# Relative bias rows: eight pairs of products and a store from 128 partitions, or one pair of products and a store from 8

## The chip, the cores and the metric

The kernel runs on one core of a Trainium2 chip. The core has five engines, which a profile calls PE (TensorE, the matrix products), DVE (VectorE), ACT (ScalarE), POOL (GpSimd) and SP (SyncE, which here only issues DMAs), and 16 DMA engines, which all issuing queues share. The metric is the time of one execution on the device in microseconds (us), lower is better. Times of several executions are given as a median.

## The reference, cut to what matters

The program is two transformer blocks in one launch, in float32, on 512 tokens and width 1024. The first block ends in a feed-forward part (1024 to 4096 and back, with a squared relu). The second block has 16 more tokens in front (528 in all) and two attention layers, both with a relative position bias:

```python
table = rel_table.astype(jnp.float32)                      # 32 buckets x 8 heads
bias = table[rel_bucket(pos[None, :] - pos[:, None])]      # one number for each head, query, key
```

The bias of a head depends only on the difference of the two positions. So for each head there is one row of 655 numbers, and the bias of a query is a window of 528 of them, shifted by one from query to query.

## The kernel before

All the matrix products of the first feed-forward part run through one pair of functions. Weights come in tiles ("units") of 128 x 1024 float32. SP loads a unit into one of two buffers (`w_raw`, line 401), ACT rounds it to a high part (`w_hi`, line 415), DVE computes the rest (`w_lo`, line 421), and PE makes three products for each of 8 slices (hi x hi, hi x lo, lo x hi, line 490): 24 products a unit. There are two buffers of each kind, addressed by turns. A unit's rounding on ACT waits for the load to land and for the unit two before it to be done on PE; the load of the unit two later waits for DVE's part (semaphore `w_split`).

The hidden width of 4096 is cut into two halves, and the order on PE is `up0`, `down0`, `up1`, `down1`. An `up` half has 16 groups of one unit, a `down` half 8 groups of two. ACT takes each group's result out of PSUM, and POOL adds those of `down` to the residual.

The bias rows are made between `down0` and `up1`. POOL has loaded a constant one-hot matrix `oh` (32 x 655) and the table `tab` (32 x 8) long before. PE then makes, for each of the 8 heads, a product whose stationary operand is that head's column of the table, repeated 128 times:

```python
lhs = tab[:, h:h + 1].to_broadcast([32, P])
pe.matmul(bank(b), lhs, oh[:, 0:512], start=True, stop=True)
pe.matmul(bank(b + 1)[:, 0:REL - 512], lhs, oh[:, 512:REL], start=True, stop=True)
```

So all 128 partitions hold the same row. A row of 655 does not fit one PSUM bank, hence two products a head. The heads take two pairs of banks by turns, so PE waits from the third head on for ACT, which copies the banks to `brow` (lines 1325 and 1326). ACT starts on them when POOL has added the last group of `down0`. After the eighth head POOL writes `brow` to a DRAM buffer `scratch` of shape (128, 8, 656) (line 1067), and later reads it back with a shift of one element a partition (`bias_back`, line 1081), which gives each query its window. POOL and ACT wait for the write (`bias_out`) only after `down1` and the norm behind it.

Of the kernel before, what the change touches and what calls it, by code (L numbers as in the profile page):

```python
# [9 lines left out]
ACT = mybir.ActivationFunctionType  # L10
AX_X = mybir.AxisListType.X
F32 = mybir.dt.float32
# [3 lines left out]
P = 128  # L16
# [27 lines left out]
QH = 8  # L44
FF2 = 2816
NF = FF2 // P
REL = 655
ROWL = 656
# [103 lines left out]
def two_block_program(nc, I, out):  # L152
    ctx = ExitStack()
    with ctx:
        sems = {}

        def sem(name):
            if name not in sems:
                sems[name] = ctx.enter_context(nc.semaphore(name))
            return sems[name]  # L160

        def at(name, shape, dt, addr):
            return nc.alloc_sbuf_tensor_at(name, shape, dt, offset=BASE + addr)
# [3 lines left out]
        def bank(b):  # L167
            return PS[:, b, :]
# [25 lines left out]
        F = A_F  # L194
# [43 lines left out]
        FL = at("ff_lo", [P, 16, S], F32R, F + 32768)  # L238

        MB = at("bias", [P, QH, T], F32, F)  # L240
        brow = at("bias_rows", [P, QH, ROWL], F32, F + 65536)
        oh = at("onehot", [32, REL], F32, F + 86528)
        tab = at("rel_table", [32, QH], F32, F + 89152)
        iq = at("idx_q", [P, 4, T], F32, F + 16896)
# [50 lines left out]
        scratch = nc.dram_tensor("bias_scratch", (P, QH, ROWL), F32, kind="Internal").ap()  # L295
# [90 lines left out]
        def acc_view(l, par, rows=P):  # L386

            a = acc_of(l, par)
            return a[0:rows, 0, :] if l.block1 else a[0:rows, :, 0:TH]
# [34 lines left out]
        def evac_loop(act, l, evac, after=None, link=None, per=0, first=0, between=None,  # L424
                      start=0, stop=None):


            def body(g, t, par, split=True, between=None):
                for j in range(l.upg):
                    if j == l.upg - 1:  # L430
                        act.wait_ge(sem("units_done"), unit_of(l, t, par, j) + 1)
                        evac(g, t, par)
                    if split or (par * l.upg + j) < 2 * l.upg - 2:
                        split_hi(act, l, t, par, j)
                    if between and j == l.upg - 1:
                        between(g)
                    if j == l.upg - 1 and after:
                        after(g, t, par)
            n = l.groups - (2 if l.last else 0) if stop is None else stop
            for g in range(first):  # L440
                body(g, g // 2, g % 2, between=between)
            pair_loop(act, link, max(first, start), n, body, per)
            if l.last and stop is None:
                for par in range(2):
                    body(n + par, n // 2, par, False)
# [61 lines left out]
        def tile_of(buf, g):  # L507

            return buf[:, bass.ds(g, 1), :].rearrange("p o n -> p (o n)")
# [16 lines left out]
        def norm_root(act, name, c0, eps):  # L526
            act.wait_ge(sem("norm_sum"), NORM[name][0] + 1)
            src = bank(6) if c0 else PS[:, 6:8, 0:TH]
            dst = rs[:, META:T] if c0 else halves(rs[:, :])
            act.activation(dst, src, ACT.Sqrt, scale=1.0 / D, bias=eps_col(eps)).then_inc(sem("norm_std"), 1)  # L530
# [115 lines left out]
        def resid_evac(act, name, l, gate=None):  # L646
            c0 = META if l.block1 else 0

            def evac(g, t, par):

                act.wait_ge(sem("added"), t * 2 + (ADDED[name] + par + 1))
                dst = et[par][:, c0:T] if l.block1 else halves(et[par][:, :])
                scale = 1.0 if gate is None else modc[:, bass.ds(g + gate, 1)]
                act.activation(dst, acc_view(l, par), ACT.Copy, scale=scale).then_inc(sem("evacuated"), 1)  # L654
            evac_loop(act, l, evac)
# [41 lines left out]
        def resid_add(pool, link, name, l, stats=None):  # L697


            c0 = META if l.block1 else 0  # L700
            if stats is not None:
                if stats:
                    pool.wait_ge(sem("norm_sum"), stats // KD)
                pool.wait_ge(sem("gn_sum"), 4)
                link(pool.memset(sacc[:, c0:T], 0.0))

            def body(g, t, par):
                evacuated(pool, l, t, par)
                apart(pool)
                r = R[:, bass.ds(g, 1), c0:T].rearrange("p o n -> p (o n)")  # L710
                e = et[par][:, c0:T]
                if stats is None:
                    pool.tensor_tensor(r, r, e, ALU.add).then_inc(sem("added"), 1)  # L713
                else:
                    link(pool.tensor_tensor(e, r, e, ALU.add))
                    squared = link.mark(pool.tensor_tensor(sqt[:, c0:T], e, e, ALU.mult))
                    pool.tensor_copy(r, e).then_inc(sem("added"), 1)
                    pool.wait_ge(link.sem, squared)
                    pool.tensor_tensor(sacc[:, c0:T], sacc[:, c0:T], sqt[:, c0:T], ALU.add).then_inc(
                        sem("sumsq_ready"), 1)  # L720
                    pool.wait_ge(sem("sumsq_ready"), t * 2 + (stats + par + 1))
            pair_loop(pool, link, 0, l.groups, body, 4 if stats is not None else 0)
# [24 lines left out]
        def step_at(s):  # L747

            return s - 5 if 0 <= s - 5 < len(STEPS_A) else None

        def expsA(n):
            return sum(4 if b == 0 else 2 for _, b in STEPS_A[:n + 1])
# [12 lines left out]
        def prA_of(n, i, hp):  # L765
            _, nq, nk, _ = TT[i]
            c = 144 if i == 0 else 0
            return prA[n % 2][hp][0:nq, c:c + nk]
# [203 lines left out]
        def _(pool):  # L972
# [90 lines left out]
            pool.dma_start(tab[:], I["rel_table_2"]).then_inc(sem("table_in"), 16)  # L1063
            resid_add(pool, link, "down0", L["down0"])

            pool.wait_ge(sem("bias_rows"), QH)
            pool.dma_start(scratch[:, :, 0:REL], brow[:, :, 0:REL]).then_inc(sem("bias_out"), 16)
            resid_add(pool, link, "down1", L["down1"], 8)

            pool.wait_ge(sem("norm_sum"), 2)  # L1070
# [57 lines left out]
        def _(act):  # L1128
# [179 lines left out]
            for half in range(2):  # L1308
                def relu(g, t, par, l=L[f"up{half}"], name=f"up{half}"):
                    act.wait_ge(sem(name + "_sq"), t * 2 + par + 1)  # L1310
                    act.activation(et[par][:, 0:S], acc_view(l, par), ACT.Relu).then_inc(sem("evacuated"), 1)  # L1311

                def sq_hi(g, t, par, name=f"up{half}"):
                    act.wait_ge(sem(name + "_sq"), t * 2 + par + 3)
                    act.activation(tile_of(FH, g), vt[par][:, 0:S], ACT.Copy).then_inc(sem(name + "_hi"), 1)
                evac_loop(act, L[f"up{half}"], relu, sq_hi)
                resid_evac(act, f"down{half}", L[f"down{half}"], 40)
                if half == 0:

                    act.wait_ge(sem("added"), ADDED["down0"] + KD + 2)  # L1320

                    for h in range(QH):
                        act.wait_ge(sem("bias_ps"), h + 1)
                        b = 4 + 2 * (h % 2)
                        act.activation(brow[:, h, 0:512], bank(b), ACT.Copy)
                        act.activation(brow[:, h, 512:REL], bank(b + 1)[:, 0:REL - 512], ACT.Copy).then_inc(
                            sem("bias_rows"), 1)
            norm_root(act, "n2", META, EPS1)
            gained_hi(act, "n3", attn_gain, HH, ("x_normed", 1))

# [97 lines left out]
            for s in range(SLOTS_A):  # L1428
                n = step_at(s)
# [188 lines left out]
            for t in range(NT):  # L1618
                b = 4 + 2 * (t % 2)
# [6 lines left out]
        def _(pe):  # L1626
# [22 lines left out]
            for p in range(PG):  # L1649
                n = min(P, NROWS - p * P)  # L1650
                b, c = (4, p * P) if p < 4 else (5, 0)
# [42 lines left out]
            for i in range(24):  # L1694
# [37 lines left out]
                if i >= 9 and (i - 9) % 4 == 0:  # L1732
# [5 lines left out]
                    if gg == 3:  # L1738
                        pe.wait_ge(sem("gn_std"), 3)
                    pe.matmul(bank(7), ones, (sacc if gg % 2 == 0 else vt[0])[:, 0:S], start=True,  # L1740
                              stop=True).then_inc(sem("gn_sum"), 1)
# [7 lines left out]
            products(pe, L["down0"], "up0_ready")  # L1749

            pe.wait_ge(sem("table_in"), 32)
            for h in range(QH):
                if h >= 2:
                    pe.wait_ge(sem("bias_rows"), h - 1)
                b = 4 + 2 * (h % 2)
                lhs = tab[:, h:h + 1].to_broadcast([32, P])
                pe.matmul(bank(b), lhs, oh[:, 0:512], start=True, stop=True)
                pe.matmul(bank(b + 1)[:, 0:REL - 512], lhs, oh[:, 512:REL], start=True, stop=True).then_inc(
                    sem("bias_ps"), 1)
            products(pe, L["up1"], None)  # L1760
            products(pe, L["down1"], "up1_ready")
            pe.wait_ge(sem("bias_rows"), QH)
            norm_sum(pe, "n2", META, 16)


# [152 lines left out]
            for g in range(5):  # L1918
                projectA(g)
                if g == 1:  # L1920
# [7 lines left out]
                    for t in range(5):  # L1928
                        n = META if t == 4 else P
                        last = pe.matmul(PS[0:n, 6, 136 + t:137 + t], sacc[:, t * P:t * P + n], ones[:, 0:1],  # L1930
                                         start=True, stop=True)
                    last.then_inc(sem("norm_sum"), 1)
            for s in range(SLOTS_A):
                n = step_at(s)
# [154 lines left out]
            for g in range(4):  # L2089
                project(g)  # L2090
                if g == 1:
# [5 lines left out]
                    for t in range(5):  # L2097
                        n = META if t == 4 else P
                        last = pe.matmul(PS[0:n, 6, 136 + t:137 + t], sacc[:, t * P:t * P + n], ones[:, 0:1],
                                         start=True, stop=True)  # L2100
# [603 lines left out]
```

## Time and profile before

| | |
|---|---|
| median of 3 runs | 2648.97 us (2642.8 to 2652.46) |
| the profiled execution | 2647.37 us |
| its span, first to last instruction | 2645.5 us |
| mean granted TensorE clock | 0.944 of full speed |
| instructions | 39964 |

The median is of executions without the profiler; the profiled execution is one more. A profile's times count from the first instruction. "Granted clock" is the share of TensorE's 2.4 GHz that it was given; 0.50 means 1.2 GHz.

### The profile page before, as it was taken

What the parts mean: (1) busy time and instruction counts of PE and PEld (TensorE: products, weight loads), DVE (VectorE), ACT (ScalarE), POOL (GpSimd) and SP (SyncE); (2) the same over time, 40 slices, a digit from 0 to 9 for tenths busy, and PEclk for the clock granted to TensorE, in tenths of its full rate; (3) what the DMA queues carried; (4) which work ended last, traced back from release to release, by engine and by line L of the source; (5) the groups of instructions that cost most, each with busy time, mean ns of one, the idle gap of its engine ahead of it and who ended that gap; (6) DMA issues with size and microseconds to landing.
All of it is one profiled execution on the core that took longest, in us unless ns stands there. A gap on an engine that the chain in (4) does not pass through costs nothing.

```text
span 2645.5 us, 39964 instructions
## 1 busy us (share of the span) xinstructions
PE 2453.2 (93%) x14683; PEld 2135.7 (81%) x14683; DVE 1371.2 (52%) x2002; ACT 1057.0 (40%) x1905; POOL 483.1 (18%) x416
## 2 busy tenths in 40 slices
PE   5899888999879999978998999999999989999998
PEld 4678766887757878857776999999978859999987
DVE  5886566423444314345773576663333344666631
ACT  5545554433423223222444433332355543333322
POOL 0000434611460000351012221210100001211200
PEclk8998889999989989978999999999999968999999
DMA  7463322332323333322210233333422211333232
GB/s 273 139 212 104 84 76 50 94 96 73 101 65 87 95 108 99 95 64 88 59 49 17 80 88 93 88 89 91 118 65 65 58 49 48 88 87 95 85 96 89
DMA packets 409222, 238.29 MB, mean 90 GB/s; under 512 B 11186, under 2 KB 400149, under 8 KB 409125
## 3 DMA queue, kind: packets, MB, share of 16 engines
q1 hardware_dynamic: 400325, 202.24, 27.4%
q0 software_dynamic: 8192, 32.59, 3.4%
q10 hardware_dynamic: 608, 2.16, 0.2%
q8 instruction: 62, 1.02, 0.2%
q14 instruction: 35, 0.29, 0.0%
HBM read 231.84 MB, written 4.98 MB: 90 GB/s over the span
## 4 chain that ended last, share of the span: by engine, by line
PE 78%; DVE 9%; ACT 5%; issue 4%; DMA 3%; POOL 2%; SPq 0%; POOLq 0%; DVEq 0%; ACTq 0%
PE PS L490 58%; PE PS L1989 5%; PE PS L1778 3%; DMA w_raw<-in_w_in_dram 1%; DVE ada_acc L636 1%; PE PS L1725 1%; PE PS L2025 1%; PE PS L2061 1%; PE PS L1793 1%; ACT w_hi L415 1%; PE PS L1857 1%; PE PS L2063 1%; DVE conv_acc L2187 1%; DVE z L2281 1%; PE PS L1893 1%
## 5 line engine op out<-in xcount | busy, mean ns | idle before, releaser
L421 DVE TENSOR_TENSOR w_lo<-w_raw,w_hi 128x1024 fp32r<-128x1024 f32 (+1 forms) x368 | 481.7, 1309 | 710.3 <-ACT w_hi L415 709.4
L490 PE MATMUL PS<-op_hi,w_hi 128*128 128x264 f32 (+2 forms) x2264 | 633.6, 330 | 32.8 <-DVE op_lo L568 10.9
L490 PE MATMUL PS<-op_lo,w_hi 128*128 128x264 f32 (+2 forms) x2264 | 630.1, 329 | 0.0
L490 PE MATMUL PS<-op_hi,w_lo 128*128 128x264 f32 (+2 forms) x2264 | 628.6, 328 | 0.0
L415 ACT ACTIVATE w_hi<-w_raw 128x1024 fp32r<-128x1024 f32 (+1 forms) x368 | 380.9, 1035 | 239.5 <-PE PS L490 206.7
L490 PEld LDWEIGHTS PS<-op_hi,w_hi 128*128 128x128 f32 (+1 forms) x2264 | 382.7, 189 | 85.3 <-issue 20.7
L490 PEld LDWEIGHTS PS<-op_hi,w_lo 128*128 128x128 f32 (+1 forms) x2264 | 381.6, 189 | 38.8 <-issue 1.3
L490 PEld LDWEIGHTS PS<-op_lo,w_hi 128*128 128x128 f32 (+1 forms) x2264 | 380.9, 189 | 37.8 <-issue 1.7
L490 PE MATMUL PS<-ff_hi,w_lo 128*128 128x512 f32 (+1 forms) x784 | 240.3, 343 | 0.0
L490 PE MATMUL PS<-ff_hi,w_hi 128*128 128x512 f32 (+1 forms) x784 | 239.9, 342 | 0.0
L490 PE MATMUL PS<-ff_lo,w_hi 128*128 128x512 f32 (+1 forms) x784 | 239.9, 342 | 0.0
L1472 ACT ACTIVATE ff_u<-PS 128x528 f32<-128x528 f32 x88 | 54.0, 613 | 332.5 <-PE PS L490 313.1
L622 POOL TENSOR_TENSOR ff_u<-ff_u,rstd 128x528 f32<-128x528 f32 x88 | 100.5, 1143 | 416.8 <-ACT ff_u L1472 388.5
L490 PEld LDWEIGHTS PS<-ff_lo,w_hi 128*128 128x128 f32 x784 | 135.6, 188 | 17.6
L490 PEld LDWEIGHTS PS<-ff_hi,w_hi 128*128 128x128 f32 x784 | 135.6, 188 | 17.5
L490 PEld LDWEIGHTS PS<-ff_hi,w_lo 128*128 128x128 f32 x784 | 135.4, 188 | 17.7
L688 POOL TENSOR_TENSOR sumsq<-sumsq,evac 128x528 f32<-128x528 f32 x21 | 29.0, 1381 | 516.7 <-ACT evac L669 516.7
L1778 PE MATMUL PS<-op_hi,w_hi 128*128 128x264 f32 (+1 forms) x272 | 62.5, 313 | 16.3 <-DVE op_lo L592 16.3
L2321 DVE TENSOR_TENSOR norm_v<-evac 128x512 f32<-128x512 f32 x32 | 22.2, 693 | 106.4 <-ACT evac L1311 106.4
L2510 DVE SCALAR_TENSOR_TENSOR ff_c<-ff_u,param_cols,ff_c 128x528 f32<-128x528 f32 x88 | 70.4, 800 | 12.6 <-DVE ff_c L2509 6.7
L713 POOL TENSOR_TENSOR resid<-resid,evac 128x512 f32 x16 | 20.7, 1292 | 295.4 <-ACT evac L654 295.4
L2509 DVE SCALAR_TENSOR_TENSOR ff_c<-ff_u,param_cols,ff_c 128x528 f32<-128x528 f32 x88 | 67.7, 770 | 12.6 <-DVE ff_c L2507 6.7
(455 smaller groups left out, 3923.2 us busy)
## 6 DMA issues: line engine op xcount, KB each, us to landing
w_raw<-in_w_up_dram SPq DMA_DIRECT2D x120, 512.0 KB, 3.8
w_raw<-in_w_in_dram SPq DMA_DIRECT2D x64, 512.0 KB, 4.0
w_raw<-in_w_down_dram SPq DMA_DIRECT2D x64, 512.0 KB, 3.9
w_ada<-in_w_ada_dram POOLq DMA_DIRECT2D x12, 2048.0 KB, 10.1
decay<-sums_scratch SPq DMA_DIRECT2D x16, 512.0 KB, 5.3
w_raw<-in_w_branch_ssd_dram SPq DMA_DIRECT2D x16, 512.0 KB, 3.9
w_raw<-in_w_in_a_dram SPq DMA_DIRECT2D x16, 512.0 KB, 3.9
w_raw<-in_w_kv_b_dram SPq DMA_DIRECT2D x16, 512.0 KB, 3.8
```

The source lines that it names most:

```text
L415: act.activation(whi[slot][:, 0:ks, :], wraw[slot][:, 0:ks, :], ACT.Copy).then_inc(sem("w_hi_ready"), 1)
L421: dve.tensor_tensor(wlo[slot][:, 0:ks, :], wraw[slot][:, 0:ks, :], whi[slot][:, 0:ks, :].bitcast(F32), ALU.subtract).then_inc(sem("w_split ...
L490: last = pe.matmul(a[0:l.cols, h, 0:cn], w[slot][:, k, 0:l.cols], x[:, kk, c0:c0 + cn], start=(j == 0 and k == 0 and w is whi and x is l.h ...
L622: pool.tensor_tensor(x, x, rs[0:L[name].cols, :], ALU.mult).then_inc(sem("scaled"), 1)
L636: ins = dve.scalar_tensor_tensor(acc[:], w[:, k, :], small[:, 8 + k:9 + k], acc[:], ALU.mult, ALU.add)
L688: pool.tensor_tensor(sacc[:, :], sacc[:, :], et[g % 2][:, :], ALU.add).then_inc(sem("sumsq_ready"), 1)
L1472: act.activation(halves(uu[par][:, 2:2 + T]), acc_view(l, par), ACT.Copy).then_inc(sem("evacuated"), 1)
L1725: last = pe.matmul(bank(1)[:, h * HDIM:(h + 1) * HDIM], mT[:, h, :], xdt[:, h * HDIM:(h + 1) * HDIM], start=True, stop=True)
L1778: last = pe.matmul(PS[0:rows, b + h, 0:TH], w[slot][:, k, 0:rows], x[:, k, h * TH:(h + 1) * TH], start=(k == 0 and w is whi and x is HH), ...
L1989: last = pe.matmul(PS[:, h, 0:TH], w[slot][:, k, :], x[:, k, h * TH:(h + 1) * TH], start=(k == 0 and w is whi and x is hi), stop=(k == KD ...
L2509: link(dve.scalar_tensor_tensor(c[:, :], u[:, 1:1 + T], w(1), c[:, :], ALU.mult, ALU.add))
L2510: dve.scalar_tensor_tensor(c[:, :], u[:, 0:T], w(0), c[:, :], ALU.mult, ALU.add).then_inc(sem("ff_conv"), 1)
```

## The change

The table itself becomes the stationary operand: 32 rows and 8 columns, one column a head. One pair of products gives the rows of all heads, on 8 partitions instead of 128. ACT copies the two banks once, 8 partitions high. The write to DRAM reads each of the 8 rows 128 times from its one partition, so `scratch` holds what it held before, and `bias_back` is as it was. The waits count one event instead of eight.

```diff
-        brow = at("bias_rows", [P, QH, ROWL], F32, F + 65536)
+        brow = at("bias_rows", [QH, ROWL], F32, F + 65536)
...
-            pool.wait_ge(sem("bias_rows"), QH)
-            pool.dma_start(scratch[:, :, 0:REL], brow[:, :, 0:REL]).then_inc(sem("bias_out"), 16)
+            pool.wait_ge(sem("bias_rows"), 1)
+            pool.dma_start(scratch.rearrange("p h n -> h p n")[:, :, 0:REL],
+                           brow[:, 0:REL].unsqueeze(1).to_broadcast([QH, P, REL])).then_inc(sem("bias_out"), 16)
...
                     act.wait_ge(sem("added"), ADDED["down0"] + KD + 2)
 
-                    for h in range(QH):
-                        act.wait_ge(sem("bias_ps"), h + 1)
-                        b = 4 + 2 * (h % 2)
-                        act.activation(brow[:, h, 0:512], bank(b), ACT.Copy)
-                        act.activation(brow[:, h, 512:REL], bank(b + 1)[:, 0:REL - 512], ACT.Copy).then_inc(
-                            sem("bias_rows"), 1)
+                    act.wait_ge(sem("bias_ps"), 1)
+                    act.activation(brow[:, 0:512], bank(4)[0:QH, :], ACT.Copy)
+                    act.activation(brow[:, 512:REL], bank(5)[0:QH, 0:REL - 512], ACT.Copy).then_inc(
+                        sem("bias_rows"), 1)
...
             pe.wait_ge(sem("table_in"), 32)
-            for h in range(QH):
-                if h >= 2:
-                    pe.wait_ge(sem("bias_rows"), h - 1)
-                b = 4 + 2 * (h % 2)
-                lhs = tab[:, h:h + 1].to_broadcast([32, P])
-                pe.matmul(bank(b), lhs, oh[:, 0:512], start=True, stop=True)
-                pe.matmul(bank(b + 1)[:, 0:REL - 512], lhs, oh[:, 512:REL], start=True, stop=True).then_inc(
-                    sem("bias_ps"), 1)
+            pe.matmul(bank(4)[0:QH, :], tab[:], oh[:, 0:512], start=True, stop=True)
+            pe.matmul(bank(5)[0:QH, 0:REL - 512], tab[:], oh[:, 512:REL], start=True, stop=True).then_inc(
+                sem("bias_ps"), 1)
             products(pe, L["up1"], None)
             products(pe, L["down1"], "up1_ready")
-            pe.wait_ge(sem("bias_rows"), QH)
+            pe.wait_ge(sem("bias_rows"), 1)
             norm_sum(pe, "n2", META, 16)
```

## Rows read from the trace of the kernel before

**Rows 1.** The page's first part: busy us, share of the span, instructions.
```profile
PE 2453.2 (93%) x14683; PEld 2135.7 (81%) x14683; DVE 1371.2 (52%) x2002; ACT 1057.0 (40%) x1905; POOL 483.1 (18%) x416
```

**Rows 2.** The page's fourth part, the chain that ended last, by engine.
```profile
PE 78%; DVE 9%; ACT 5%; issue 4%; DMA 3%; POOL 2%; SPq 0%; POOLq 0%; DVEq 0%; ACTq 0%
```

**Rows 3.** The same chain in order of time, 949 to 1005: start, us, what.
```profile
949.79 17.00 PE PS L490 x75
966.79 1.05 PE PS L1757 x2
967.84 0.24 PE PS L1758 x2
968.09 0.86 PE PS L1757 x2
...
983.01 0.48 PE PS L1758 x2
983.49 21.54 PE PS L490 x86
```

**Rows 4.** The chain over the whole span: the piece of `up1` and `down1`.
```profile
983.49 177.63 PE PS L490 x768
```

**Rows 5.** Stretches by time: us, busy by engine, granted clock, DMA share, GB/s.
```profile
983.40:986.50 3.10, 3.10 (x8) 2.49 (x8) 0.00 (x0) 0.78 (x2) 1.44 (x2) 0.50 0.14 54
986.50:990.00 3.50, 3.50 (x16) 2.82 (x15) 0.00 (x0) 0.00 (x0) 0.00 (x0) 1.00 1.02 403
```

**Rows 6.** Timeline 955 to 1000, DVE, ACT and POOL: start, us, engine, line, what.
```profile
968.67 1.57 DVE L421 TENSOR_TENSOR w_lo<-w_raw,w_hi 128x1024 fp32r<-128x1024 f32 x1 [4.96 <-ACT w_hi L415]
...
969.19 0.60 ACT L1325 ACTIVATE bias_rows<-PS 128x512 f32<-128x512 f32 x1 [0.55 <-PE PS L1758]
969.69 0.28 ACT L1326 ACTIVATE bias_rows<-PS 128x143 f32<-128x143 f32 x1
...
984.02 0.28 ACT L1326 ACTIVATE bias_rows<-PS 128x143 f32<-128x143 f32 x1
984.60 0.90 POOL L1067 DMA_DIRECT2D bias_scratch<-bias_rows  x1 [15.45 <-ACT bias_rows L1326]
```

**Rows 7.** Timeline of SP from 970 to 971, its one instruction.
```profile
970.43 0.37 SPq L401 DMA_DIRECT2D w_raw<-in_w_up_dram  x1
```

**Rows 8.** DMA issues of that stretch: KB each, us to landing.
```profile
w_raw<-in_w_up_dram SPq DMA_DIRECT2D x1, 512.0 KB, 4.1
```

**Rows 9.** The tile `w_raw` from 983 to 994: SP's one load.
```profile
L401 SPq DMA_DIRECT2D w_raw<-in_w_up_dram x1: 373/373/373, 993.8 to 993.8; - x1
```

**Rows 10.** DMA issues of the whole span: the bias write.
```profile
bias_scratch<-bias_rows POOLq DMA_DIRECT2D x1, 2620.0 KB, 8.9
```

**Rows 11.** Stretches: the load of `oh` (32 partitions) and the bias write.
```profile
775.60:775.90 0.30, 0.19 (x1) 0.00 (x0) 0.00 (x0) 0.07 (x1) 0.00 (x0) 0.50 1.15 279
985.90:992.80 6.90, 6.90 (x30) 5.55 (x29) 1.14 (x2) 2.03 (x3) 0.15 (x1) 0.95 0.98 389
```

**Rows 12.** DMA issues from 128 to 130: KB each, us to landing.
```profile
w_ada<-in_w_ada_dram POOLq DMA_DIRECT2D x1, 2048.0 KB, 8.8
w_raw<-in_w_in_dram SPq DMA_DIRECT2D x1, 512.0 KB, 9.2
```

**Rows 13.** The same from 1200 to 1203.
```profile
bias<-bias_scratch POOLq DMA_DIRECT2D x1, 2112.0 KB, 9.4
w_raw<-in_w_in_a_dram SPq DMA_DIRECT2D x1, 288.0 KB, 7.9
```

**Rows 14.** Timeline of POOL, 60 to 200.
```profile
128.25 0.88 POOL L985 DMA_DIRECT2D w_ada<-in_w_ada_dram  x1 [19.11 <-DVE ada_acc L636]
```

**Rows 15.** The chain from 125 to 150: a load and what it released.
```profile
129.27 9.21 DMA w_raw<-in_w_in_dram
138.47 0.02 issue
138.50 1.07 ACT w_hi L415
```

**Rows 16.** Timeline 138 to 141: PE goes on.
```profile
140.94 0.51 PE L490 MATMUL PS<-op_hi,w_hi 128*128 128x512 f32 x1 [0.38 <-DVE w_lo L421]
```

**Rows 17.** Timeline of POOL, 1195 to 1216: the read of the written buffer.
```profile
1200.08 0.96 POOL L1081 DMA_DIRECT2D bias<-bias_scratch  x1 [0.30 <-POOL sumsq L1075]
```

## The prediction

> **What bounds the kernel now.** I first read the page's busy shares [rows 1]: PE is busy 93% of the span, the next engine half of it. The chain of waits says the same: 78% of what set the end lies on PE, 3% on transfers [rows 2]. So time taken off PE comes off the end, unless something else is then late. Next I read that chain in order of time around the change [rows 3]. `down0`'s products end at 966.79, `up1`'s begin at 983.49, and everything between is the bias rows: 16.7 us in which PE does nothing for the main line. Third, the stretches by granted clock [rows 5]: the clock is still at 0.50, the 1.2 GHz level, when `up1` begins, and at 1.00 from 986.5.
>
> **What the change takes off PE.** One head costs 1.05 + 0.24 = 1.3 us at the full clock; later heads do the same at half clock, and the chain of the eight ends at 983.49 [rows 3]. After the change one such pair is left. Its moving side is as long as before (512 and 143 columns), so I cost it at the same 1.3 us although its stationary side is narrower; below that, at 0, it would give 1.3 us more. `up1` would begin at 966.8 + 1.3 = 968.1, that is 15.4 us earlier. Its first unit of weights is ready then, because its second one's `w_lo` is made by 968.67 + 1.57 = 970.24 [rows 6] and units come in order.
>
> The clock adds something. From 983.4 to 986.5 PE did 8 products at 0.50 [rows 5]. One product at full clock costs 177.63 us / 768 = 0.23 us [rows 4], so 8 cost 1.85 us instead of 3.1: 1.3 us. After the change PE goes from `down0` to `up1` with only 1.3 us of narrow products between, and I take the 1.3 us as gained (bound: 0). Together: 15.4 + 1.3 = 16.7 us off, if nothing else is late.
>
> **What moves.** ACT makes 2 copies instead of 16. They depend on the columns, so 0.60 and 0.28 us as before; they start at 969.19, when POOL has added the last group, and end at 969.97 [rows 6]. ACT is needed by `up1` only when its first unit ends, at 968.1 + 5.5 = 973.6 (24 products of 0.23 us), so the copies cost nothing; their cover is 3.6 us. The smaller buffer and the changed counts cost nothing, for no engine stands at those waits. POOL issued the write 984.60 - 984.30 = 0.3 us after the last copy [rows 6], so it will now issue it at 970.3 instead of 984.6. In POOL's own queue nothing stands behind it until `down1`. It is read back at 1200.08 [rows 17], so a write of any length below has landed by then.
>
> **Whom the earlier write meets.** Before, the write began at 984.6 and took 8.9 us, so it landed at 993.5 [rows 6, 10]. It met no load: SP had issued one at 970.43 that landed 4.1 us later, and the next at 993.8 [rows 7, 8, 9]. Now the write begins together with the load of 970.43, `up1`'s fourth unit, which does not move, since the `w_lo` that frees its buffer ends at 970.24 as before. What happens when a load starts into a transfer of POOL's is in the trace. POOL issued 2048 KB of `w_ada` at 128.25, landing 8.8 us later, at 137.05; the load issued at 129.27 took 9.2 us instead of 4, landing at 138.47 [rows 12, 14, 15]. The same at 1200: a read of 2112 KB that took 9.4 us, and a load of only 288 KB that took 7.9 [rows 13]. In both, the load lands about when POOL's transfer has landed; I take 1.4 us later. From there to PE it is 140.94 - 138.47 = 2.5 us, for `w_hi` and `w_lo` [rows 15, 16].
>
> Without a delay PE starts the fourth unit at 968.1 + 3 x 5.5 = 984.6. If the write takes d us from issue to landing, the unit can start at 970.3 + d + 1.4 + 2.5 = d + 974.2. PE stands still for d - 10.4 us. After such a stop the clock must come back once more; before, that cost 1.3 us, and after a longer one perhaps twice that, so I take 1.9. The change is thus d - 10.4 - 16.7 + 1.9 = d - 25.2 us where d is over 10.4, and -16.7 where it is not. Later loads queue behind this one and land a few us after it, and PE then has 5.5 us of work for each, so I count one stop.
>
> **How long the write takes.** The old one moved 2.683 MB at 389 GB/s out of 128 partitions, and filled the DMA engines (share 0.98) [rows 11]. No row shows a large transfer out of 8 partitions. Bounds: if the few partitions don't matter, 8.9 us, and 1.3 more for the load beside it (32 KB on each of 16 engines, at 389 / 16 = 24.3 GB/s an engine): d = 10.2, no stop. If a partition gives no more than in the old write, 389 / 128 = 3.0 GB/s, then 8 give 24.3 GB/s, and d = 110 + 2 = 112 us (the 2 us is what 8.9 has over the 6.9 us of moving). Between them stands the load of `oh`: same queue, same rows of 2620 bytes, 32 partitions, 279 GB/s for 0.3 us [rows 11], which is 8.7 GB/s a partition. 8 such partitions give 70 GB/s, so 38 + 2 = 40 us. That is the nearest row, but a burst so short, and of writes into the partitions, may flatter; I go one seventh of the way from 40 to 112 and take **d = 50 us** (an estimate; 54 to 56 GB/s).
>
> The Trainium skill, page "SBUF — State Buffer", section "Door 1: The DMA port swizzle", says that DMA rate depends on how many of SBUF's ports the partitions reach; by its table partitions 0 to 7 reach two, each good for about 27 GB/s. By that rule the write takes 2.683 MB / 54 GB/s = 50 us and 2 more, d = 52, and the sum would be +27 us instead of +25; by the row alone (d = 40) it is +15. It speaks against this change, and no trace here shows it.
>
> **The sum.** 50 - 25.2 = +24.8 us on the profiled execution's 2647.4: **2672 us**. The median of the runs is 1.6 us above that execution, which I leave out.
>
> **Rivals.** *The slow write starves no load* (the other side: faster). The two transfers that show the link [rows 12, 13] were fast ones that kept all the engines full. A write held up by its source leaves the engines idle much of the time, and load packets might slip in between. Then the load lands in time (it has until 982.1, 11.7 us after its issue), and the full 16.7 us are won: 2630.7 us. Against it: a DMA engine may have to finish one packet before the next, whoever holds it up. A write with d under 10.4 ends here too. Whatever happens, from d = 25.2 downward the change isn't slower.
>
> *Each of the 8 rows keeps one engine busy* (about as fast as before). Half of the 16 engines then do all of the write, at the 24.3 GB/s an engine of the old one: 195 GB/s, 13.8 + 2 us, and 1.3 for the load beside it, d = 17. PE stops 6.6 us, and the sum is 17 - 25.2 = -8.2: 2639 us. For it: the old rate is just what 16 busy engines gave, and nothing in the trace shows partitions to be a limit. Against it: it needs 24 GB/s out of one partition, against 3.0 and 8.7 in the rows. The page "DMA: Bandwidth & Descriptors" of the Trainium skill, section "Rules for kernel authors", says that an outermost dimension of 8 confines a transfer to 8 engines; by that rule alone this rival would be the result. It and the ports don't exclude each other.
>
> *The change does nothing to PE's line* is excluded by [rows 3]: six of the eight heads wait for banks and leave.
>
> **How the numbers follow.** Something under 0.5% (13 us) can't be told from no change here. Chances: the starved load with a slow write 0.50, no starved load 0.28, one engine a row 0.22. The first is slower by over 13 us from d = 38 on, which I give 0.45, with 0.05 below. The second is faster by 16.7 us: 0.28. The third is within the bound but for 0.02 beyond it. So faster 0.30, same 0.25, slower 0.45. The forecast is of the likeliest case, whose own range is 2660 (d = 38) to 2688 (d = 66). Since the cases that are not slower hold half the chance, the whole range must reach the second's 2630.7, less 4 us for the spread of runs: 2627 to 2688. What is left out is mostly d over 66, some 0.12, and a little below.
>
> **What would show it.** In the profile after: two bias products at 966.8 and `up1` from about 968.1 at clock 1.00; the write issued near 970.3, landing some 50 us later, at 50 to 70 GB/s; the load of 970.4 landing just behind it; a stop of PE near 984.6 of some 40 us that ends with a `w_lo`; then no other difference. I am wrong in size if the write's time is not 40 to 66 us, wrong in the link if the load lands within 12 us while the write still runs, and wrong in the gain if `up1` does not begin about 15 us earlier.

## The result, and the profile after

The change made the kernel slower: 2675.43 us (median of 5, 2667.97 to 2680.47) against 2648.97 (now of 5 executions, with the same median), a ratio of 1.0101 with a 95% interval of 1.0078 to 1.0124. That is +26.5 us; the forecast was 2672, or +24.8 on the profiled execution, in a range from 2627 to 2688.

The page's first part for the changed kernel, which answers to [rows 1]: busy us, share of the span, instructions.

```profile
span 2678.7 us, 39894 instructions
PE 2445.2 (91%) x14655; PEld 2132.5 (80%) x14655; DVE 1370.6 (51%) x2002; ACT 1051.7 (39%) x1891; POOL 483.3 (18%) x416
```

The change does what it says: 28 products and 14 copies are gone and PE is busy 8 us less. Yet the span grew, so PE now waits for something. The page's fourth part [rows 2] says for what: a load of the `up` weights stands at 2% among the lines.

```profile
PE 76%; DVE 9%; ACT 5%; DMA 4%; issue 4%; POOL 2%; SPq 0%; POOLq 0%; ACTq 0%; DVEq 0%
PE PS L490 56%; PE PS L1983 5%; PE PS L1772 3%; DMA w_raw<-in_w_up_dram 2%; DMA w_raw<-in_w_in_dram 1%; DVE ada_acc L636 1%; PE PS L1724 1%; PE PS L2019 1%; PE PS L2055 1%; PE PS L1787 1%; ACT w_hi L415 1%; PE PS L1851 1%; PE PS L2057 1%; DVE w_lo L421 1%; DVE conv_acc L2181 1%
```

The chain of the changed kernel in order of time, 949 to 1040 (start, us, what), where [rows 3] stood before:

```profile
948.78 18.81 PE PS L490 x83
967.59 0.95 PE PS L1751 x2
968.54 0.24 PE PS L1752 x2
968.78 5.80 PE PS L490 x24
...
977.67 49.50 DMA w_raw<-in_w_up_dram
...
1027.19 1.06 ACT w_hi L415
...
1028.28 1.24 DVE w_lo L421
...
1029.56 10.57 PE PS L490 x37
```

`up1` begins 1.2 us after the bias products do, where it took 16.7. But the chain leaves PE at the end of the first unit and goes through a load that was issued at 977.67 and landed 49.5 us later. The DMA issues of three stretches of a microsecond, from 971, 977 and 983 (KB each, us to landing), against [rows 8, 10]:

```profile
w_raw<-in_w_up_dram SPq DMA_DIRECT2D x1, 512.0 KB, 4.9
bias_scratch<-bias_rows POOLq DMA_DIRECT2D x1, 2620.0 KB, 55.5
...
w_raw<-in_w_up_dram SPq DMA_DIRECT2D x1, 512.0 KB, 49.5
...
w_raw<-in_w_up_dram SPq DMA_DIRECT2D x1, 512.0 KB, 45.4
```

POOL issued the write at 971.08, so it landed at 1026.6; the load of 977.67 landed at 1027.17 and the one of 983.23 at 1028.6. The load of 971.25, nearly simultaneous with the write, took only 4.9. PE's own stop is one line of its timeline; the bracket is the idle time before the product and what ended it:

```profile
1029.56 0.79 PE L490 MATMUL PS<-op_hi,w_hi 128*128 128x512 f32 x1 [38.32 <-DVE w_lo L421]
```

Stretches of the changed kernel (us, busy by engine, granted clock, DMA share, GB/s), where [rows 5, 11] stood: before the stop, inside it, and behind it.

```profile
976.00:984.60 8.60, 8.60 (x38) 6.95 (x37) 4.35 (x6) 2.85 (x5) 0.00 (x0) 1.00 0.61 84
1000.00:1020.00 20.00, 0.00 (x0) 0.00 (x0) 0.00 (x0) 0.00 (x0) 0.00 (x0) 0.50 0.50 55
1030.00:1060.00 30.00, 30.00 (x124) 24.17 (x124) 12.52 (x16) 9.69 (x16) 0.00 (x0) 0.94 0.36 103
```

Inside the stop nothing computes. The DMA engines are half held and move 55 GB/s, where the old write moved 389 at a share of 0.98 [rows 11].

To compare kernels without the scatter of whole executions, I time one **stage** in each trace: from the first bias product to the first product behind `down1`, a sum for the next norm. The latter in the kernel before and in the changed one (PE's timeline):

```profile
1167.37 2.04 PE L520 MATMUL PS<-sumsq,mats 128*128 128x512 f32 x2 [6.26 <-POOL sumsq L719]
```

```profile
1191.60 2.04 PE L520 MATMUL PS<-sumsq,mats 128*128 128x512 f32 x2 [6.27 <-POOL sumsq L719]
```

By the timeline the first bias products start at 966.72 and 967.52, so the stage takes 200.65 us before and 224.08 after: **+23.4 us**.

### The profile page after: what moved, and what is told of

Same layout as the page of the kernel before. It is cut to its first block, busy times and chain, and to the rows that moved or that the text cites. A ratio compares the mean times of both kernels' runs of the same rounds, so it can differ in the third digit from the quotient of the medians.

```text
span 2678.7 us, 39894 instructions
## 1 busy us (share of the span) xinstructions
PE 2445.2 (91%) x14655; PEld 2132.5 (80%) x14655; DVE 1370.6 (51%) x2002; ACT 1051.7 (39%) x1891; POOL 483.3 (18%) x416
## 4 chain that ended last, share of the span: by engine, by line
PE 76%; DVE 9%; ACT 5%; DMA 4%; issue 4%; POOL 2%; SPq 0%; POOLq 0%; ACTq 0%; DVEq 0%
PE PS L490 56%; PE PS L1983 5%; PE PS L1772 3%; DMA w_raw<-in_w_up_dram 2%; DMA w_raw<-in_w_in_dram 1%; DVE ada_acc L636 1%; PE PS L1724 1%; PE PS L2019 1%; PE PS L2055 1%; PE PS L1787 1%; ACT w_hi L415 1%; PE PS L1851 1%; PE PS L2057 1%; DVE w_lo L421 1%; DVE conv_acc L2181 1%
## 5 line engine op out<-in xcount | busy, mean ns | idle before, releaser
L490 PEld LDWEIGHTS PS<-op_lo,w_hi 128*128 128x128 f32 (+1 forms) x2264 | 381.4, 189 | 37.2 <-issue 1.4
```

The source lines that it names most:

```text
L490: last = pe.matmul(a[0:l.cols, h, 0:cn], w[slot][:, k, 0:l.cols], x[:, kk, c0:c0 + cn], start=(j == 0 and k == 0 and w is whi and x is l.h ...
```

## The experiments

The theory: the write's rate is set by its 8 neighbouring source partitions; it holds the DMA engines that the weight loads need; PE stops until it is done. Rivals: the rate comes from the DRAM side (rows of different heads interleaved), from reading the same row 128 times, or from only 8 of the 16 engines taking part; the loads are slow only if they begin together with the write, or the stop isn't the write's doing at all.

All results in one table. The edits below are cut to what matters: semaphore counts, the second product of a pair, the copies and the read-back are left out unless they are the point. "Write" is from issue to landing, "stop" the sum of PE's waits of over 1 us for `w_lo` during the write, "stage" the change of the stage against 200.65 us. Time and ratio are against runs of the kernel before on the same chip (2649.28 us for the four rows from rows128 on, 2651.02 for the next three, 2652.97 for the last two).

| kernel | write, us | stop, us | stage | time, us | ratio (95%) |
|---|---|---|---|---|---|
| the change | 55.5 | 38.3 | +23.4 | 2675.43 | 1.0101 (1.0078 to 1.0124) |
| rows128 | 12.5 | 0 | -16.8 | 2630.60 | 0.9928 (0.9911 to 0.9946) |
| apart4 | 18.3 | 1.35 | -15.3 | 2634.03 | 0.9936 (0.9915 to 0.9957) |
| rows16 | 28.9 | 7.7 + 2.1 | -3.9 | 2649.79 | 0.9995 (0.9980 to 1.0009) |
| chunk5 | five writes, about 65 in all | 48.0 | +33.4 | 2685.83 | 1.0133 (1.0109 to 1.0158) |
| act_queue | not listed | 31.2 + 5.2 | +23.3 | 2676.92 | 1.0099 (1.0079 to 1.0119) |
| act_chunk5 | five writes | 36.8 + 7.7 | +30.9 | 2685.08 | 1.0131 (1.0113 to 1.0149) |
| layout | 56.2 | 39.0 | +23.9 | 2675.27 | 1.0088 (1.0068 to 1.0108) |
| write_alone | 55.3 | 34.3 | +36.7 | 2688.98 | 1.0147 (1.0129 to 1.0165) |
| dram_spread | 2.0, then 14.6 | 0 | -16.4 | 2635.30 | 0.9948 (0.9926 to 0.9969) |

### rows128: one pair of products, a store from 128 partitions

Each column of the table is repeated 16 times, so that the one pair of products fills 128 partitions, each of which is written 8 times. The buffer in DRAM has the heads outermost. rows16 is the same with `n = 2`: partitions 0 to 15, 64 copies of each.

```diff
+tabw = at("rel_table_wide", [32, n * QH], F32, F + 89216)      # n = 16
+pool.tensor_copy(tabw[:].rearrange("p (h r) -> p h r", h=QH),
+                 tab[:].unsqueeze(2).to_broadcast([32, QH, n]))
-pe.matmul(bank(4)[0:QH, :], tab[:], oh[:, 0:512], start=True, stop=True)
+pe.matmul(bank(4)[0:n * QH, :], tabw[:], oh[:, 0:512], start=True, stop=True)
-pool.dma_start(scratch.rearrange("p h n -> h p n")[:, :, 0:REL],
-               brow[:, 0:REL].unsqueeze(1).to_broadcast([QH, P, REL]))
+pool.dma_start(scratch.rearrange("h (r c) n -> (h r) c n", r=n)[:, :, 0:REL],
+               brow[:, 0:REL].unsqueeze(1).to_broadcast([n * QH, P // n, REL]))
```

> One pair of products as in the changed kernel, but the table's columns stand 16 times in the stationary operand, so each head's row comes out on 16 partitions and the write reads 128 partitions, 8 copies each (the DRAM buffer is laid out by head first, and read back accordingly). Theory (few source partitions make the write slow, and the slow write holds up the loads): the write lands in about 10 us again, no load is held up, PE goes on without a stop, and only the gain of the one pair is left: 15 to 17 us faster than before, near 2633 us. Rival (the loads are hurt by the write being issued beside them at all, whatever its speed): a load still lands late, PE stops, and the gain is mostly lost, 2640 us or more. Rival (the narrow products or the smaller copies cost something not seen): less than 10 us gained.

The chain of rows128, 960 to 1075 (start, us, what), and its write among the DMA issues:

```profile
967.95 1.05 PE PS L1755 x2
969.00 0.24 PE PS L1756 x2
969.25 105.93 PE PS L491 x458
```

```profile
bias_scratch<-bias_rows POOLq DMA_DIRECT2D x1, 2620.0 KB, 12.5
```

PE runs through without a stop. Products and copies are as few as in the change and the write is issued as early; only its source differs. So going to a single pair of products is worth -16.8 us in the stage, and the rest of the change's result is the store from 8 partitions. This is also the best version of all, 18.7 us below the kernel before.

### apart4 and rows16: how many source partitions, and how far apart

apart4 has four copies of each head's column, and the write takes only every fourth partition, so 8 sources remain (0, 4, ..., 28), each written 128 times, in the change's layout.

```diff
-               brow[:, 0:REL].unsqueeze(1).to_broadcast([QH, P, REL]))
+               brow[0:4 * QH:4, 0:REL].unsqueeze(1).to_broadcast([QH, P, REL]))
```

> As the changed kernel, still 8 source rows of one partition each written 128 times by 8 engines, but the 8 rows lie on partitions 0, 4, 8, ... 28 instead of 0 to 7. Theory (neighbouring partitions share a way out of the memory of about 26 GB/s, 52 GB/s for the 8): now each row has a way of its own, the write is bound by 8 engines at 24 GB/s and lands in 16 to 18 us; the load caught in it lands by 990 and PE stops for 1 us or not at all: about 2633 to 2640 us. Rival (a single partition, or a single row read again and again, gives 6.5 GB/s however the rows lie): the write stays at 50 to 56 us and the time at about 2675 us.

> As the kernel with 128 source partitions, but each head's row lies on 2 partitions: 16 source partitions, 0 to 15, 64 copies each. Theory (ways shared by 4 neighbouring partitions, 26 GB/s each): 104 GB/s, the write takes 27 to 30 us; the load caught in it lands about when the write does, near 1000, PE stops for 10 to 13 us, and the time is about that of before, 2643 to 2652 us. Rival (the engines are the limit: 8 rows gave 8 engines, 16 rows give 16): the write takes about 10 us and the time is 2633 us. A third reading (one write row keeps one engine, 6.5 GB/s each) gives the same 27 us as the theory; the kernel with the rows 4 partitions apart tells those two apart.

The write of apart4 and of rows16 among their DMA issues, the latter with the load that SP issued at 973.49, 0.2 us behind the write:

```profile
bias_scratch<-bias_rows POOLq DMA_DIRECT2D x1, 2620.0 KB, 18.3
```

```profile
bias_scratch<-bias_rows POOLq DMA_DIRECT2D x1, 2620.0 KB, 28.9
w_raw<-in_w_up_dram SPq DMA_DIRECT2D x1, 512.0 KB, 19.7
```

Eight sources with the same rows, copies and layout: neighbours need 55.5 us, every fourth partition 18.3. So it isn't the number of rows, nor that each is read 128 times, nor the 8 outermost entries. The rates follow from POOL's queue in the stretch in which the write's packets move, 974.2 to 1026.3 in the change, 976.1 to 1001.9 in rows16, 971.7 to 986.3 in apart4 (packets, MB, share of 16 engines):

```profile
q0 software_dynamic: 1040, 2.69, 48.5%
...
q0 software_dynamic: 528, 2.68, 92.2%
...
q0 software_dynamic: 1040, 2.69, 47.5%
```

That is 2.69 MB / 52.1 us = 52 GB/s for 8 neighbours, 104 for 16 neighbours and 184 for 8 four apart; the last is near the 195 at which the prediction priced 8 engines. The runs leave open whether four or eight neighbours share one limit: eight sharing 52 GB/s would allow apart4 some 208, which is above what it reached too. The Trainium skill, page "SBUF — State Buffer", section "Door 1: The DMA port swizzle", puts a transfer's rate down to the ports that its partitions reach, about 27 GB/s for each group of four here; the traces agree with it for 8 and 16 neighbours (52 and 104 GB/s), and for 8 four apart, where an estimate by its figure is 216, they show 184, with loads moving beside the write.

rows16 was expected to have its load land when the write does. It didn't: the load beside the write was caught (19.7 us), but landed at 993.2, 9 us before the write. So PE stopped there at the fourth unit (7.7 us) and again for the next load (2.1).

### chunk5 and act_chunk5, act_queue: the packets that loads meet

chunk5 cuts the write into five of 131 columns; act_queue has ACT issue the write; act_chunk5 does both.

```diff
+for c in range(0, REL, REL // 5):
+    pool.dma_start(scratch.rearrange("p h n -> h p n")[:, :, c:c + REL // 5],
+                   brow[:, c:c + REL // 5].unsqueeze(1).to_broadcast([QH, P, REL // 5]))
```

```diff
-pool.wait_ge(sem("bias_rows"), 1)
-pool.dma_start(...)
+act.wait_ge(sem("bias_rows"), 1)        # behind the two copies
+act.dma_start(...)
```

> As the changed kernel, but the write is cut by columns into five writes of 131 columns each (524 bytes a piece instead of 2620), all from partitions 0 to 7. Theory (a load waits because the engines take packets of the two queues by turns, and a packet of the slow write is ten times a load's): the whole write still takes 50 to 60 us, but a load's 64 pieces an engine now stand behind 64 small ones, so loads issued during it land in 5 to 13 us and PE stops little or not at all: 2630 to 2640 us. Rival (an engine held up by a slow source serves nobody else until the write has ended): a load still takes until the end of the write, near 50 us, and the time stays near 2675 us.

chunk5 inside its stop, and POOL's queue from 969 to 1065 (packets, MB, share of 16 engines):

```profile
1000.00:1020.00 20.00, 0.00 (x0) 0.00 (x0) 0.00 (x0) 0.00 (x0) 0.00 (x0) 0.50 0.97 54
...
q0 software_dynamic: 1360, 2.70, 52.2%
```

The small pieces never came to be: 2.68 MB of this went in 640 packets of 4192 bytes, eight pieces of 524 in each. So it says nothing on small packets, and the five writes together took longer than the 50 to 60 us expected: the last landed some 65 us after the first was issued. It says something else: the five writes hold all 16 engines (share 0.97) and still move 54 GB/s. Half the engines idle is thus not what limits the change's write. And with all engines held, PE's stop is longer, 48 us.

> As the changed kernel, the same write from partitions 0 to 7, but ACT issues it after its two copies instead of POOL. POOL's write left in 512 pieces of 5240 bytes, two rows each; if ACT's queue sends each row of 2620 bytes as a piece of its own, there are 128 an engine instead of 64. Theory (a busy engine takes a load's piece and a write's piece by turns): the write still takes 50 to 57 us; the load issued near 977.7 has its 64 pieces an engine done after about half of it and lands near 1003 (25 us), the next one near the write's end; PE stops twice, 12 to 15 us each, and the time is 2660 to 2675 us. Rival (an engine held up by the slow source serves nobody until the write has ended): the load lands only with the write, after 49 us, and there is one stop of 38 us, near 2675 us.

ACT's queue in act_queue over the same stretch, the load issued at 972.16 beside the write, and the two stops of PE:

```profile
q10 hardware_dynamic: 1032, 2.68, 26.1%
...
w_raw<-in_w_up_dram SPq DMA_DIRECT2D x1, 512.0 KB, 43.2
...
1017.79 0.79 PE L490 MATMUL PS<-op_hi,w_hi 128*128 128x512 f32 x1 [31.20 <-DVE w_lo L421]
1030.15 0.79 PE L490 MATMUL PS<-op_hi,w_hi 128*128 128x512 f32 x1 [5.18 <-DVE w_lo L421]
```

Here a packet is one row (2.68 MB / 1024 = 2620 bytes), half of what POOL's queue sends (2.68 MB in 512 packets, beside packets of a few bytes). They move from 972.5 to 1026.6, 50 GB/s again, so POOL's queue is not what makes the write slow. If write and loads took strict turns, halving the packet would halve the time of a caught load, to about 25 us. It took 43. This is not the load that the expectation named: here the one beside the write, the fourth unit's, is caught, and it landed at 1015.4, 11 us before the write was through. The fifth unit's, issued at 978.57, took 49.2 and landed 1.2 us behind the write, much as in the change. So PE stops twice, for 36.4 us together, and the stage is the same. Loads and write do share the engines, but not by one packet each. An estimate: 1024 packets on half of the engines are 128 on each in 54 us, so 43 us are some 102 of them, against the 64 pieces of 512 bytes that the load has on each engine: about 1.6 to one.

> As the kernel with ACT's queue, but the write is cut by columns into five of 131 columns, 524 bytes a piece, all on the one queue: 640 small pieces an engine. (The same cut on POOL's queue did not make small pieces: POOL sent them in packets of some 4 KB.) Theory (pieces by turns): the write still takes 50 to 57 us at about 52 GB/s, but a load's 64 pieces wait behind 64 of 524 bytes, some 5 us: loads land in 7 to 13 us, PE stops for 2 us at most, about 2633 to 2640 us. Rival (a held-up engine serves nobody): the loads land with the write's end and the time stays at 2670 us or more.

The chain of act_chunk5 from 972 on (start, us, what):

```profile
972.65 0.55 ACTq L1326
...
973.24 4.15 ACTq L1326
...
977.41 13.30 ACTq L1326
...
990.74 12.20 ACTq L1326
...
1002.97 12.70 ACTq L1326
...
1018.91 17.93 DMA w_raw<-in_w_up_dram
```

The time (2685 us) is no test of the theory, because a new wait decided it: ACT itself stood in the issue of the five writes until 1015.67 and could round no weights. But one row is telling: a load issued at 973.1, just behind the first of the five writes, landed 15.2 us later, while ACT's queue was still moving at 1030. It stands among the DMA issues:

```profile
w_raw<-in_w_up_dram SPq DMA_DIRECT2D x1, 512.0 KB, 15.2
```

So a load is not shut out until the write is done (rows16 and act_queue say the same); it gets a share by packets, and in this one load small packets on the other queue (524 bytes) went with a shorter wait, 15.2 us where act_queue's 2620 bytes had 43.2. The Trainium skill, page "DMA: Bandwidth & Descriptors", section "Queues, rings and completion order", says that queues on one engine take turns by packets; these traces agree in kind, with unequal shares.

### layout: the DRAM side alone

The change with the heads outermost in DRAM, as in rows128, and nothing else.

```diff
-scratch = nc.dram_tensor("bias_scratch", (P, QH, ROWL), F32, kind="Internal").ap()
+scratch = nc.dram_tensor("bias_scratch", (QH, P, ROWL), F32, kind="Internal").ap()
-pool.dma_start(scratch.rearrange("p h n -> h p n")[:, :, 0:REL], ...)
+pool.dma_start(scratch[:, :, 0:REL], ...)
-src = bass.AP(scratch.tensor, P - 1, [[QH * ROWL - 1, P], [ROWL, QH], [1, T]])
+src = bass.AP(scratch.tensor, P - 1, [[ROWL - 1, P], [P * ROWL, QH], [1, T]])
```

> As the changed kernel, but the DRAM buffer is laid out by head first, so that each head's 128 copies lie one behind the other (2624 bytes apart instead of 20992), and it is read back accordingly. This is the layout that the kernels with 16 and 128 source partitions used. Theory (the source partitions set the write's time): the write still takes 50 to 57 us and the time is near 2675 us. Rival (the scattered places in DRAM made it slow, and the layout cured it in the kernels with more partitions): the write takes under 30 us and the time is 2650 us or less.

Its write and a stretch inside its stop:

```profile
bias_scratch<-bias_rows POOLq DMA_DIRECT2D x1, 2620.0 KB, 56.2
...
1000.00:1020.00 20.00, 0.00 (x0) 0.00 (x0) 0.00 (x0) 0.00 (x0) 0.00 (x0) 0.50 0.50 55
```

Nothing changes: +23.9 us in the stage. The order in DRAM is not the cause, and what rows128 won over the change it didn't win by its layout.

### write_alone: the other half of the change

The eight pairs of products and 16 copies of the kernel before are kept (each pair now for all heads at once), and only the write is the new one, out of 8 partitions. The edit is shown against the changed kernel.

```diff
-pe.matmul(bank(4)[0:QH, :], tab[:], oh[:, 0:512], start=True, stop=True)
+for h in range(QH):
+    if h >= 2:
+        pe.wait_ge(sem("bias_rows"), h - 1)
+    b = 4 + 2 * (h % 2)
+    pe.matmul(bank(b)[0:QH, :], tab[:], oh[:, 0:512], start=True, stop=True)
+    ...
```

> The one half of the change without the other: eight pairs of products and sixteen copies, as the kernel before has them (each pair now computes all heads on 8 partitions, eight times the same), and then the changed kernel's write from partitions 0 to 7. Theory (the two effects are separate and add up): PE leaves the bias products at 983.5 as before, the write is issued at 984.6 and takes 50 to 57 us; the first load caught is the one near 994, it lands with the write near 1041, PE can go on at 1043 instead of 1007: a stop of 35 to 38 us, and the time is 34 to 42 us over that of before, 2683 to 2692 us. Rival (the loads are only hurt because the write now begins at the same time as one of them): the load issued 9 us after the write's start lands in time and the change is under 10 us.

Its chain (start, us, what): the last pair of products, the first unit of `up1`, the load that PE waits for.

```profile
979.89 0.47 PE PS L1758 x2
980.37 8.53 PE PS L490 x24
...
991.99 45.51 DMA w_raw<-in_w_up_dram
```

The write was issued at 981.5, this load 10.5 us later, and still it took 45.5: a load need not begin together with the write to be caught. Alone, the write costs +36.7 us in the stage. With rows128's -16.8 the two parts add up to +19.9, where the change has +23.4. The rest is the stop, which is 4 us shorter here (34.3): PE was still at the lower clock level when `up1` began (a mean of 0.65 from 980.4 to 988.9), so its first unit lasted 8.53 us rather than 5.80 and covered 2.7 us more of the write, and the write was issued 1.1 us after `up1` began rather than 2.3.

### dram_spread: the same rows, spread from DRAM

The 8 rows go to DRAM once (20.5 KB), and a second DMA spreads them from there.

```diff
+brows = nc.dram_tensor("bias_once", (QH, ROWL), F32, kind="Internal").ap()
+pool.dma_start(brows[:, 0:REL], brow[:, 0:REL])     # then waits for it
-pool.dma_start(scratch.rearrange("p h n -> h p n")[:, :, 0:REL],
-               brow[:, 0:REL].unsqueeze(1).to_broadcast([QH, P, REL]))
+pool.dma_start(scratch[:, :, 0:REL],
+               brows[:, 0:REL].unsqueeze(0).to_broadcast([P, QH, REL]))
```

> The changed kernel's products and copies, but the write from partitions 0 to 7 writes each row once (21 KB) to a second DRAM buffer, and a second DMA of POOL's spreads these to the 128 copies, from DRAM to DRAM, with the 128 places outermost. Theory (8 partitions as the source are what is slow, not reading the same bytes 128 times): the small write lands in about 2 us, the second in 9 to 16 us, loads land 3 to 8 us late, PE stops for 3 us at most, and the time is 13 to 18 us under that of before, 2632 to 2637 us. Rival (reading the same rows again and again is what is slow): the second write takes 30 us or more and the time is that of before or more.

```profile
bias_once<-bias_rows POOLq DMA_DIRECT2D x1, 20.5 KB, 2.0
...
bias_scratch<-bias_once POOLq DMA_DIRECT2D x1, 2620.0 KB, 14.6
```

These two DMA issues show that the same 8 rows, read 128 times, spread in 14.6 us when they don't come out of 8 partitions of SBUF, and no stop is left. Reading a row again is not what is slow; apart4, which reads each row 128 times out of SBUF, says the same.

## Why the prediction was right, point by point

- **The gain on PE.** Forecast 16.7 us, of which 1.3 are the clock. rows128, which has this gain and no stop, measures 16.8 in the stage. `up1` began 1.2 us after the bias products, not 1.3, and ran at 1.00 (968.7 to 984.6); its first unit took 5.80 us, not 5.5.
- **ACT's copies cost nothing, and the write goes out 0.3 us behind them.** Right. ACT's and POOL's timelines after:

```profile
970.52 0.26 ACT L1325 ACTIVATE bias_rows<-PS 8x143 f32<-8x143 f32 x1
...
971.08 1.11 POOL L1067 DMA_DIRECT2D bias_scratch<-bias_rows  x1 [1.09 <-ACT bias_rows L1325]
```

- **How long the write takes.** Forecast 50 us, measured 55.5: its packets moved for 52 us at 52 GB/s where the forecast had 48 at 56, and the rest, mostly the time from issue to the first packet (3.2 us), is 3.5 where it had 2. The reason behind the number, that the 8 partitions are the limit, holds (layout, apart4, rows16). The 52 that the prediction worked out from the ports in the Trainium skill, page "SBUF — State Buffer", was nearer than my fraction of the way between two rows, which had no mechanism and landed near by luck. The nearest row, the load of `oh` [rows 11], would have given 40; no run shows why it was so far off (32 partitions, a burst of 0.3 us, the other direction).
- **Which load is caught: the step that failed.** I named the load beside the write (970.43 before, 971.25 after), the fourth unit's. It landed in 4.9 us. The write's first packet moved only 3.2 us after its issue; by 974.2 the write had moved nothing and the load 666 of its 1024 packets (512 KB in pieces of 512 bytes), as the queues from 971.2 to 974.2 show (q1 is SP's; POOL's q0 has no packet yet):

```profile
q1 hardware_dynamic: 666, 0.34, 43.3%
q8 instruction: 1, 0.02, 3.2%
```

  The load of [rows 12] had come 1.0 us after POOL's transfer, this one 0.2. It was a near thing: in rows16, just as close behind the write, the load had 395 packets by 976.1, just before the write's first, and took 19.7 us; in act_queue, where the write's first packet came 0.8 us after its issue, it took 43.2. In the change the next two loads were caught, issued 6.6 and 12.2 us after the write. So PE stops at the fifth unit, one unit (5.5 us) later than forecast: the stop is the write's time less some 17 us, not less 10.4. In the three kernels in which one POOL write catches the fifth unit's load first and `up1` starts at full clock, it is 55.5 - 38.3 = 17.2, 56.2 - 39.0 = 17.2 (layout) and 18.3 - 1.35 = 17.0 (apart4). With 55.5 the forecast's formula would give a stop of 45.1 and +30.3 us; the stage measured a stop of 38.3 and +23.4. The write was 5.5 us longer and the cover 6.8 us longer than forecast, and the two nearly cancelled: that is luck, and the forecast's +24.8 is closer than its steps deserve. The range, 2627 to 2688, held both signs, with a chance of 0.45 on slower.
- **From the write's landing to PE.** Forecast 1.4 us to the load's landing and 2.5 to PE; measured 1027.17 - 1026.6 = 0.6 and 1029.56 - 1027.17 = 2.4. That a caught load lands with the write holds here, but not in rows16 and act_queue, where the first caught load landed 9 and 11 us ahead of it.
- **One stop, and the clock once more.** Right: PE is busy all of 1030 to 1060, at a mean clock of 0.94. Of 30 us that is 0.06 x 30 / 0.5 = 3.6 at the lower level, half of it lost, or 1.8 us; the forecast had 1.9. The stage adds up: -16.8 + 38.3 + 1.8 = +23.3, measured +23.4.
- **The rivals.** *The slow write starves no load* falls by the chain of the changed kernel. Only its outcome lives on, for a write of some 17 us or less: in rows128 and dram_spread a load still took 7.2 and 11.4 us instead of 4, but PE's work covered it. *One engine a row, 2639 us* is what apart4 all but measured: 8 sources that don't share a limit, 18.3 us where I had worked out 17, and 2634. Its premise, 8 engines, is true of the change as well (share 0.50), but the limit of neighbouring partitions lies far below it.

**What stays open.** The profiled execution of the change is the slowest of its five and stands 33.1 us above that of before: 0.8 come ahead of the bias products, 23.4 in the stage, 8.9 behind it. The last goes with the clock: behind the stage PE does the same 10056 products, busy for 1402.5 us instead of 1392.3, at a mean granted clock of 0.94 instead of 0.95. One such place, 6 us at the same distance behind the stage, before and after:

```profile
1287.40:1293.40 6.00, 5.61 (x35) 4.55 (x35) 5.30 (x7) 2.95 (x6) 0.00 (x0) 1.00 0.33 91
...
1311.60:1317.60 6.00, 6.00 (x18) 4.12 (x18) 3.69 (x5) 2.72 (x5) 0.00 (x0) 0.50 0.27 77
```

It isn't steady either: layout, with the same write and stop, has 2675.79 - 2647.4 = 28.4 us, of which 4.0 ahead (970.74 against 966.72), 23.9 in the stage and 0.5 behind. Why the clock fell at other places I did not find. Nor is it settled what fixes the share of packets between a write and the loads, or why the write's first packet came 3.2 us after its issue here and 1.5 in the kernel before.

## What to carry to other kernels

Before a DMA is made to read from few neighbouring partitions, price it: here 8 neighbours gave 52 GB/s, 16 gave 104, and 8 that lay four apart 184, where 128 partitions had given 389. Fewer rows on the chip can be bought without that price, as here by widening the stationary operand so that one pair of products fills all 128 partitions (0.7% faster than before, where the change is 1% slower). A slow transfer is not harmless because nobody waits for it: it holds its engines, and the prefetches of the main line behind it starve, so compare its length with the time that the prefetched buffers cover. Here that was about 17 us: PE worked on for 20.2 us after the write's issue (until 991.24), and 3.0 pass from its landing to PE. What the write cost beyond that cover went to the end about one for one (from apart4 to the change: 37.2 us of write, 38.7 of stage).

## What the runs showed that I had not expected

- Five writes at once held all 16 engines (share 0.97) at the same 54 GB/s (1000 to 1020) as one that held 8: a held engine is no sign of bytes moved.
- POOL's queue put several rows into one packet (two of 2620 bytes, eight of 524), ACT's queue one row into each, for the same access pattern.
- Issuing DMAs of many small pieces from ACT blocked ACT: the third to fifth of act_chunk5 held it 12.2 to 13.3 us each, 42.9 us for the five.
